# Moving the C and H projections of a hybrid mixer: gate and value of both halves first, one C and H half on each side of the long convolution

**Trace summary.** How to read it: one execution, slowest core, us unless ns; L and a number is a source line. 1 busy time by engine, 2 the same in 40 slices (tenths; PEclk the granted TensorE clock), 3 DMA queues, 4 the chain that set the end, 5 groups by cost and what they waited for, 6 DMA issues and landing times.

```text
span 3416.8 us, 50978 instructions; the slowest of 8 cores (3398.1 to 3416.8 us)
## 1 busy us (share of the span) xinstructions
PE 3252.5 (95%) x16080; PEld 1552.1 (45%) x16080; DVE 1739.7 (51%) x3008; ACT 1436.7 (42%) x2741; POOL 661.4 (19%) x996
## 2 busy tenths in 40 slices
PE   6789999799999999999999999999999999999997
PEld 2535444444445444544445444454444544454443
DVE  5555325663367533674347742476336753367433
ACT  3454312663327521474324732266332753147421
POOL 3311003220032100330014200232003310033000
PEclk9999999899999999999999999999999999999999
DMA  7968645644564544444548355354556545444451
GB/s 155 210 144 157 115 76 102 156 84 77 111 179 112 84 77 74 115 102 81 108 89 223 70 79 76 79 137 78 78 108 186 114 81 80 75 114 91 78 79 54
DMA packets 136327, 366.36 MB, mean 107 GB/s; under 512 B 32384, under 2 KB 41856, under 8 KB 136064
## 3 DMA queue, kind: packets, MB, share of 16 engines
q0 software_dynamic: 66048, 227.58, 40.4%
q1 hardware_dynamic: 69472, 134.47, 12.4%
q10 hardware_dynamic: 544, 1.05, 0.1%
HBM read 530.81 MB, written 34.60 MB: 165 GB/s over the span
## 4 chain that ended last, share of the span: by engine, by line
PE 85%; DMA 6%; ACT 4%; DVE 2%; issue 2%; SPq 1%; POOL 0%; DVEq 0%; ACTq 0%; POOLq 0%
PE ps L453 85%; ACT arena L464 3%; DMA wbf<-arena 3%; DMA arena<-wts 2%; DVE arena L468 1%; DVE arena L478 1%; DMA arena<-xT 1%; DMA arena<-arena 0%; DMA outT<-arena 0%; SPq L781 0%; DVE arena L943 0%; ACT L492 0%; POOL arena L468 0%; ACT L464 0%; SPq L832 0%
## 5 line engine op out<-in xcount | busy, mean ns | idle before, releaser
L453 PE MATMUL ps<-arena 128*128 128x512 bf16 (+2 forms) x16072 | 3251.1, 365 | 153.5 <-ACT arena L464 41.7
L453 PEld LDWEIGHTS ps<-arena 128*128 128x128 bf16 x16072 | 1551.4, 98 | 1852.4 <-issue 209.1
L464 ACT ACTIVATE arena<-arena 128x512 bf16<-128x512 f32 (+4 forms) x1361 | 769.0, 616 | 1163.2 <-DVE arena L468 1092.3
L468 DVE TENSOR_TENSOR arena<-arena 128x512 f32<-128x512 f32 (+1 forms) x1280 | 868.3, 689 | 688.3 <-ACT arena L464 671.0
L468 DVE TENSOR_TENSOR arena<-ps,arena 128x512 f32<-128x512 f32 (+1 forms) x448 | 304.3, 688 | 677.6 <-PE ps L453 579.5
L464 ACT ACTIVATE arena<-ps 128x512 f32<-128x512 f32 (+1 forms) x608 | 360.9, 595 | 623.2 <-PE ps L453 604.6
L419 POOL DMA_DIRECT2D arena<-wts x400 | 214.9, 538 | 1779.3 <-PE ps L453 1719.5
L464 ACT ACTIVATE arena<-ps,arena 128x256 f32<-128x256 f32 (+2 forms) x441 | 229.2, 535 | 152.2 <-DVE arena L474 71.3
L468 DVE TENSOR_TENSOR arena<-arena,ps 128x512 f32<-128x512 f32 x256 | 175.7, 686 | 114.0 <-PE ps L453 107.8
L468 POOL TENSOR_TENSOR arena<-arena 128x512 f32<-128x512 f32 x128 | 169.4, 1330 | 277.0 <-ACT arena L464 185.1
L473 POOL TENSOR_SCALAR arena<-arena 128x256 bf16<-128x256 f32 x128 | 135.7, 1060 | 382.8 <-DVE arena L956 277.3
(11 more groups left out here) (14 smaller groups left out, 48.0 us busy)
## 6 DMA issues: line engine op xcount, KB each, us to landing
arena<-wts POOLq DMA_DIRECT2D x400, 512.0 KB, 5.8
arena<-wbf SPq DMA_DIRECT2D x64, 512.0 KB, 5.3
arena<-wbf SPq DMA_DIRECT2D x48, 576.0 KB, 3.9
arena<-xT SPq DMA_DIRECT2D x30, 512.0 KB, 5.9
outT<-arena SPq DMA_DIRECT2D x6, 2048.0 KB, 9.6
arena<-xT SPq DMA_DIRECT2D x6, 2048.0 KB, 9.9
arena<-bands POOLq DMA_DIRECT2D x16, 576.0 KB, 8.1
wbf<-arena SPq DMA_DIRECT2D x16, 576.0 KB, 10.5
```

The source lines that it names most:

```text
L453: ins = e.matmul(ps.ap, lhsT=l_, rhs=r_, start=(first and i == 0), stop=(last and i == n - 1))
L464: return e.activation(**kw)
L468: S.op(eng, lambda e: e.tensor_tensor(out=out.ap, in0=a.ap, in1=b.ap, op=op), reads=[a, b], writes=[out])
```

**Starting point.**

| | us |
|---|---|
| time, median of 2 | 3424.88 (3423.76 to 3426.01) |
| the profiled execution's own time | 3418.34 |
| its span | 3416.8 |
| TensorE matmuls busy | 3252.5 (95%) |
| VectorE busy | 1739.7 (51%) |
| ScalarE busy | 1436.7 (42%) |
| GpSimd busy | 661.4 (19%) |
| share of TensorE in the chain that ended last | 85% |

**Computes.**

```
u = rms_norm(h, norm_mix_g[l])                    # h: (8, 4096, 1024)
z = einsum("bsd,de->bse", u, w_in)
b_a, c_a, h_a, v_b, g_b = split(z, 5)             # each 512 channels wide
y_a = b_a * causal_dwconv(c_a * h_a, conv_a_w)    # 3 taps
glu = v_b * sigmoid(g_b)
cb  = causal_dwconv(glu, conv_b_w) + conv_b_bias  # 31 taps
y_b = silu(layer_norm(cb, ln_b_g, ln_b_b))
h   = h + einsum("bse,ed->bsd", concat([y_a, y_b]), w_out)
```

**Change tried.** Gate and value of both halves are projected first, and the relayout to `glc` starts. Then come C and H of half 0, the convolution, the start of the LayerNorm task, C and H of half 1, B, and the output projection. The list that orders the weights follows.

```diff
@@ order of the weights
                 for jp in range(2):
-                    seq += [w_id(l, C_G + jp), w_id(l, C_V + jp), w_id(l, C_C + jp), w_id(l, C_H + jp)]
+                    seq += [w_id(l, C_G + jp), w_id(l, C_V + jp)]
+                seq += [w_id(l, C_C), w_id(l, C_H)]
                 seq += [("c", l * 8 + i) if ti == 0 else b_id(l, W_CONV + i) for i in range(8)]
+                seq += [w_id(l, C_C + 1), w_id(l, C_H + 1)]
                 seq += [w_id(l, C_B), w_id(l, C_B + 1)]
@@ mixer
             gv_part(0)
-            ch_part(0)
             gv_part(1)
             touch(AF.Ln)
             copy("dve", glc.r3(0, NG, 0, HM), gluh[l].r3(0, NG))
...
                     S.dma_group(eng, items, sem[f"si{a}{half}"])
-            ch_part(1)
+            ch_part(0)
...
             spawn(ln_task())
+            ch_part(1)
             sb_ = [ring_get(w_id(l, C_B)), ring_get(w_id(l, C_B + 1))]
```

**After the run.** New time over old: 1.0028, so close to no change.

The changed kernel is slower by a little: the ratio of its time to the kernel before is 1.0028, with a 95% interval of 1.0017 to 1.0039, which is 6 to 13 us on 3424.88. The median over all its 29 runs is 3436.84 us; the kernel before has 3486.39 us over 28 runs in the same comparison, because both lists hold executions in which one die ran at a lower granted clock, and the ratio leaves those out.

What follows compares the result with a forecast made beforehand. TensorE was taken to bound the kernel, so only its idle time could be won: 3424.9 - 22 (ScalarE wait in seven mixers) - 6 (first tile) = 3397 us. Range 3375 to 3428 us, with 0.93 for within 2%.

Steps and rivals of the forecast that it cites:

- The wait on ScalarE before the first attention scores vanishes: Settled mixers, after the convolution: the 3.37 us wait all but vanishes, about 3.2 us in each of seven mixers, 22 us.
- The 41.7 us that were read as the same wait: TensorE's waits on ScalarE in all: the 3.37 us wait was said to show as 41.7 us over 22 times.
- VectorE falls some 3 us behind, and the PSUM banks absorb that: After the convolution: 9.31 us of C and H meet about 7 of 12.90 us; PSUM banks absorb the 3 us lag.
- The relayout of the gated values keeps the same cover: Relayout of the gated values before the convolution: still covered by one C and H half; no gain counted.
- The first tile wins 6 us: First tile, second mixer: C and H cover 13.8 of an 18.70 us wait; GpSimd's queue takes some back; 6 us won.
- The strongest way to be slower: VectorE's backlog costs 3 us in each of eight mixers, GpSimd's queue 15 us in first tile, no gain: 3464 us.
- One sum for all cores: Whole kernel: one sum, 3424.9 - 22 - 6 = 3397 us, with no separate figures for different cores.

**Why the prediction was wrong.**

The prediction was 3397 us, and the kernel came out 0.28% slower than before. The main cause of the loss is a queue in the first tile. In the changed kernel the small copies of the second C and H half (halo columns that VectorE needs) stand on GpSimd behind weight loads, and these wait for the stores of the band matrices. On the slowest core VectorE waited 22.8 us for one copy of 0.2 us, its PSUM banks stayed full, and TensorE stood still for 19.7 us in the first mixer. With those small operations moved to ScalarE and VectorE in the first tile alone, and all else as in the changed kernel, the ratio to the kernel before went from 1.0028 to 0.9916. With the old order in the first tile alone it went to 0.9952, and with the new order in the first tile alone it was 1.0033. A second step failed beside it: the gain expected in the later mixers was taken back by a wait on VectorE.

Point by point:

- *The wait on ScalarE before the first attention scores vanishes, about 3.2 us in each of seven mixers, 22 us.* It vanishes, but the term was too large. On core 0 of the kernel before, the wait stands in six mixers, not seven (3.36, 2.90, 3.36, 3.37, 2.52 and 3.37 us, 18.9 us in all); the first tile has none of it. The 41.7 us that were read as the same wait hold others too, such as three of 2.88 us and eight of 0.73 us elsewhere in the layers. In the changed kernel no settled mixer has it.
- *VectorE falls some 3 us behind, and the PSUM banks absorb that.* Wrong, and it took back nearly all of that gain. VectorE was busy 28.8 of the 30.3 us after the convolution. Its fourth product with B came some 9 us after the matmuls for it: B's eight groups take 13.8 us and ended at 2287.83, so the fourth ended near 2280.9, and the product ran at 2290.33. The banks did absorb this while B lasted, but the output projection reads the result of that product: a data dependency that no free bank covers. It cost TensorE 3.3 to 3.6 us in each settled mixer of core 6, about the size of the wait removed. The time from the MLP of layer 1 to the MLP of layer 2 in tiles 2 to 4, which holds one mixer, stayed the same to within a microsecond on the mean core (402.4, 401.7 and 401.8 us, before 401.4, 401.7 and 401.3). The prediction had put VectorE's 9.31 us for C and H against "about 7" of the 12.90 us of the stretch after the convolution, a share that no row gave; but VectorE must also do the four B products of the first 512 positions in time, and it waits for GpSimd in between (0.8 us there). With 6.7 us of VectorE work a mixer left out, the wait fell from 3.3 to 1.5 us.
- *The relayout of the gated values keeps the same cover, so nothing is won there.* The cover is the same in length, but it moved 13.8 us earlier and away from the second large load. In layer 1 of tiles 2 to 4 the wait before the convolution, 1.1 to 5.3 us over the cores of the kernel before, is gone on six of the eight cores of the changed kernel. With the old order kept in the first tile the mean core won 10 us in these three mixers. This gain the prediction did not have.
- *The first tile wins 6 us.* Wrong, and it decides the sign. The prediction priced GpSimd's blocked queue in the second mixer only, at about 8 us against 13.8 us of cover. There it was near: from the first mark (the start of layer 1's MLP in the first tile) to the second (that of layer 2) the mean core won 7.1 us, and with the small operations off the queue it won 8.6 us more. But the same queue stands in the first mixer, which the sum put at nothing: 11.2 us were lost on the mean core up to the first mark, where the kernel with the small operations moved wins 4.9 us.
- *The strongest way to be slower* named both mechanisms, VectorE's backlog and the blocked queue, with 15 us in the first tile. The latest core was 14.1 us behind at the first mark. It set them against no gain; the runs show two gains beside them, the waits on ScalarE and on the relayout, so the kernel came out near 3434 us and not near 3464.
- *One sum for all cores.* The sum was made on one core's rows. The first stall of the C and H half is 3.16 us on core 5 and 12.80 on core 6; that their stores and loads end at different times is the likely reason, but no run varied it. The mean core came out 2.8 us faster, and the slowest 11.3 us slower (medians of 3411.0 and 3408.2, 3423.6 and 3434.9); the time is the slowest's.

With the small operations moved the kernel comes out at 0.9916, which is 3396 us and so the very time predicted. That is luck: of the 29.1 us won there on the mean core up to the start of the last MLP, the first tile gave 20.6 and the six later mixers 8.5, where the sum had 6 and 22.

That the copies wait on the queue itself, and not on the DMA engines, agrees with the Trainium skill, "DMA: Bandwidth & Descriptors", section "Anatomy of one DMA — SWDGE (gpsimd) path": any semaphore wait of a DMA happens on the issuing sequencer before dispatch. The trace shows it here as loads with 3.62 to 5.92 us of idle time before each and the copy right behind the last. The same page, section "SWDGE vs HWDGE vs iDMA", has a cast during a DMA as GpSimd's alone. The weights are read as float32 and written as bf16, so by that these loads could not simply go to SyncE's queue; no run here tried it.

What stays open: why the six later mixers, in the new order, win 10.0 us on the mean core behind a first tile in the old order, 8.5 us behind one with the small operations moved, and 3.9 us behind the stalled one. The late cores 4 and 6 of the changed kernel still have 4.19 and 4.12 us before the first settled convolution where the other six have none there, though four of those wait 1.5 to 3.9 us for a weight load right behind it; transfers of cores that have drifted apart may take part, but no run varied that alone.

**What to carry to other kernels.**

Before work is moved across a stage, list for every engine what stands ahead of it in that engine's program at its new place, DMA issues that wait on semaphores first: a copy of 0.2 us behind a blocked load held TensorE for 12.8 us, and with it and its neighbours moved to other engines the ratio went from 1.0028 to 0.9916. A stage that fits on TensorE is priced on the vector engine too, up to the first matmul that reads its result; here the free PSUM banks covered late evictions, and the late operand still cost 3.3 us. And where the time is the slowest core's, read a disputed wait on all cores: the mean core won here while the slowest lost.

**What the runs showed of the hardware.**

A wait of TensorE has a tail. After the 3.3 us wait of the changed kernel the granted clock was 0.59 for about 4 us, where it was 1.00 before it and after that (core 6; in each row the stretch, its length, then busy us and instructions of PE, PEld, DVE, ACT and POOL, the granted clock, the DMA share and GB/s):

```profile
2287.80:2291.10 3.30, 0.03 (x1) 0.00 (x0) 3.30 (x6) 2.25 (x6) 2.31 (x4) 1.00 0.16 40
2291.10:2295.30 4.20, 4.15 (x12) 1.59 (x13) 2.90 (x5) 4.07 (x9) 2.89 (x6) 0.59 0.26 64
2295.30:2299.00 3.70, 3.70 (x19) 1.67 (x18) 0.00 (x0) 0.00 (x0) 0.12 (x1) 1.00 0.74 217
```

The kernel before has 0.57 in the 4 us after its 3.37 us wait. Behind the 1.54 us wait of the kernel with fewer taps for the second half of C and H the clock stayed at 1.00 (core 0):

```profile
1458.00:1462.00 4.00, 3.96 (x19) 1.87 (x20) 4.00 (x5) 3.62 (x9) 3.22 (x5) 1.00 0.36 87
```

So a wait of 3.3 us cost an estimated 1.7 us more than its own length (0.41 of 4.2 us, worked out from the second row). Halving it seems to have won the tail as well: the later mixers of that kernel are 3.2 us shorter each, where the wait itself became 1.8 us shorter in most. 0.59 is a mean of the two levels, 1.2 and 2.4 GHz, over the stretch.
